# Zero products in TensorE's head, contiguous first loads, score reads that keep their maximum, and a new order of steps

**Profiler page.** One profiled execution on the slowest core, in us unless ns is written; L12 is line 12 of the kernel. 1 busy time (PEld: TensorE's weight loads), 2 busy tenths in 40 slices (PEclk: granted clock), 3 DMA queues, 4 the chain that ended last, 5 costly groups with the idle time before them and its releaser, 6 DMA issues.

```text
span 513.8 us, 6729 instructions; the slowest of 8 cores (511.2 to 513.8 us)
## 1 busy us (share of the span) xinstructions
PE 488.4 (95%) x2595; PEld 403.9 (79%) x2595; DVE 425.2 (83%) x472; ACT 349.9 (68%) x420; POOL 73.3 (14%) x78
## 2 busy tenths in 40 slices
PE   2799999999999999999997999999999999999995
PEld 2797888778878877897975698787888877888884
DVE  1588989968999998999999988487753888989895
ACT  4677586594774754875568996657656688777774
POOL 0111003333337253124100000000000000000000
PEclk9799999999999999999999999999999999999999
DMA  8962876428615924596699879569988999999931
GB/s 187 339 204 91 253 239 212 165 82 231 199 63 178 265 49 165 174 185 241 217 243 278 300 224 310 165 205 311 289 300 263 320 339 339 336 345 341 345 113 42
DMA packets 18672, 117.47 MB, mean 229 GB/s; under 512 B 2192, under 2 KB 2640, under 8 KB 5968
## 3 DMA queue, kind: packets, MB, share of 16 engines
q1 hardware_dynamic: 18496, 116.77, 72.6%
q10 hardware_dynamic: 144, 0.26, 0.1%
HBM read 116.47 MB, written 0.56 MB: 228 GB/s over the span
## 4 chain that ended last, share of the span: by engine, by line
PE 88%; DVE 4%; DMA 3%; ACT 2%; issue 1%; SPq 0%; DVEq 0%; ACTq 0%
PE ps L383 25%; PE ps L387 25%; PE ps L386 24%; PE ps L697 2%; DMA ring<-mem_dram 2%; PE ps L741 2%; DMA con<-con_dram 2%; PE ps L717 1%; PE ps L711 1%; PE ps L860 1%; PE ps L875 1%; PE ps L802 1%; ACT w_hi L359 1%; PE ps L964 1%; PE ps L945 1%
## 5 line engine op out<-in xcount | busy, mean ns | idle before, releaser
L365 DVE TENSOR_TENSOR ring<-ring,w_hi 128x2048 fp32r<-128x2048 f32 x68 | 158.0, 2330 | 16.1 <-ACT w_hi L359 15.8
L359 ACT ACTIVATE w_hi<-ring 128x2048 fp32r<-128x2048 f32 x68 | 130.4, 1920 | 27.4 <-PE ps L387 21.2
L383 PE MATMUL ps<-tokens,w_hi 128*128 128x512 f32 (+2 forms) x288 | 102.8, 357 | 0.0
L386 PE MATMUL ps<-tokens,w_hi 128*128 128x512 f32 (+2 forms) x288 | 99.0, 344 | 0.0
L1252 ACT ACTIVATE work<-ps 128x512 f32<-128x512 f32 (+3 forms) x88 | 47.8, 554 | 70.7 <-PE ps L387 36.3
L387 PE MATMUL ps<-tokens,ring 128*128 128x512 f32 (+2 forms) x256 | 90.3, 353 | 0.0
L2103 DVE SCALAR_TENSOR_TENSOR work<-work,taps,work 128x512 f32<-128x512 f32 (+1 forms) x96 | 75.4, 790 | 4.8 <-ACT work L1252 1.5
L383 PE MATMUL ps<-w_hi,work 128*128 128x512 f32 (+1 forms) x166 | 66.1, 398 | 1.1 <-DVE work L2005 1.0
L387 PE MATMUL ps<-w_hi,work 128*128 128x512 f32 (+1 forms) x166 | 64.8, 391 | 0.0
L383 PEld LDWEIGHTS ps<-tokens,w_hi 128*128 128x128 f32 x288 | 55.3, 192 | 8.0 <-issue 2.0
L386 PEld LDWEIGHTS ps<-tokens,w_hi 128*128 128x128 f32 x288 | 55.3, 192 | 7.2 <-issue 1.2
(11 more groups left out here) (212 smaller groups left out, 816.8 us busy)
## 6 DMA issues: line engine op xcount, KB each, us to landing
ring<-w_all_dram SPq DMA_DIRECT2D x68, 1024.0 KB, 9.3
late<-w_all_dram SPq DMA_DIRECT2D x15, 1024.0 KB, 11.4
tokens<-w_all_dram SPq DMA_DIRECT2D x11, 1024.0 KB, 17.8
work<-sums_dram SPq DMA_DIRECT2D x8, 512.0 KB, 10.3
work<-w_all_dram SPq DMA_DIRECT2D x4, 1024.0 KB, 16.7
work<-x_all_dram SPq DMA_DIRECT2D x4, 512.0 KB, 8.0
ring<-w_all_dram SPq DMA_DIRECT2D x2, 512.0 KB, 11.4
late<-g_ssm_dram SPq DMA_DIRECT2D x1, 1024.0 KB, 10.4
```

Of the source, the lines that this page charges most:

```text
L359: act.activation(m.w_hi[:, u % NR_HI], m.raw[SLOT[u]], ACT.Copy).then_inc(sem["w_hi_ready"], 1)
L365: dve.tensor_tensor(m.w_lo[SLOT[u]], m.raw[SLOT[u]], m.w_hi[:, u % NR_HI].bitcast(F32), ALU.subtract).then_inc(sem["w_lo_dve"], 1)
L383: mm = pe.matmul(out, l_hi, r_hi, start=start, stop=False)
L386: pe.matmul(out, l_hi, r_lo, start=False, stop=False)
```

**Timings so far.**

- median of 3 runs: 517.09 us (515.94 to 526.03)
- the profiled execution's own time: 515.54 us
- its span, slowest core: 513.8 us
- spans of the 8 cores: 511.2 to 513.8 us
- PE busy: 488.4 us (95%)
- DVE busy: 425.2 us (83%)
- ACT busy: 349.9 us (68%)
- POOL busy: 73.3 us (14%)
- chain that ended last: PE 88%, DVE 4%, DMA 3%, ACT 2%, issue 1%

**Reference program.**

```python
u = rms_norm(x, g_mix);  q, k, v, z, xBC, dt, gates = split(u @ w_in)
# branch A: windowed attention, 16 heads of 64, keys within 128 tokens
s = q @ k.T / 8 - slope[head] * |t - s|                 # -inf outside the window
m = max(max(s), sink[head]);  p = exp(s - m)
a = (p / (sum(p) + exp(sink[head] - m))) @ v
# branch B: depthwise conv of 5 taps on xBC, SiLU, forward and backward Mamba-2 scans
y = rms_norm((y_fwd + y_bwd + d_skip * xs) * silu(z), g_ssm)
x = x + (sigmoid(gA) * (a @ W_A) + sigmoid(gB) * (y @ W_B)) @ W_out
x = x + cross_attention(x, mem)                          # 4 heads, 256 memory tokens
x = x + (silu(h_gate) * h_up) @ W_down                   # hidden width 2816
out = rms_norm(x, g_final)
```

**Change tried.**

- Twelve matmuls of a zeroed tile go ahead of the first turn of tokens, and eleven more behind the second one. Their result is not used.
- The host lays the tokens out chunk after chunk, and the first unit as two blocks, so that each of these loads reads one contiguous block of 512 KB. The unit's first half is loaded ahead of the last chunk of tokens instead of behind it, its second half behind.
- The low part of the first half moves from behind the tokens' splits on VectorE into them; the first projection is that of tile 0, ahead of the turns of chunks 2 and 3.
- GpSimd divides the queries by the head's slope, so that a score read is `(score - distance) * slope` with an accumulated maximum that begins at the sink. The reductions and the maximum with the sink go.
- Nearly all lists of steps get a new order.

```diff
-NR = R_SINK + HEADS
+R_STEEP = R_SINK + HEADS
+NR = R_STEEP + HEADS
+def slope(n):
+    return 2.0 ** (-8.0 * (head_at(n) + 1) / HEADS)
...
     def first_half():
-        sp.dma_start(m.raw[0][:, 0:D], dram["w_all"][0:P, 0:D]).then_inc(sem["first_landed"], 16)
+        sp.dma_start(m.raw[0][:, 0:D], dram["w_all"][0:P // 2, :].rearrange("a (b c) -> (a b) c", c=D)).then_inc(sem["first_landed"], 16)
...
             if u == 0:
-                src, dst = src[:, D:], dst[:, D:]
+                src, dst = dram["w_all"][P // 2:P, :].rearrange("a (b c) -> (a b) c", c=D), dst[:, D:]
...
     def tokens(s):
-        sp.dma_start(m.x_tm[:, s], dram["x_all"][:, s * D:(s + 1) * D]).then_inc(x_landed[s], 16)
+        sp.dma_start(m.x_tm[:, s], dram["x_all"][s * P:(s + 1) * P, :]).then_inc(x_landed[s], 16)
...
     load_identity()
+    tokens(2)
     load_token_gain()
-    tokens(2)
+    first_half()
+    tokens(3)
     unit("x", 0, 0)
+    unit("x", 0, 1)
     load_taps()
-    tokens(3)
-    first_half()
-    unit("x", 0, 1)
...
+    def idle_products(n):
+        pe.wait_ge(sem["zeros"], 1)
+        for _ in range(n):
+            pe.matmul(ps[:, TURNED_BANKS[1][1], 0:P], m.zs[:, 0:P], m.zs[:, P:2 * P], start=True, stop=True)
...
     def turn_query(n):
-        pe.wait_ge(sem["proj_read"], RES["q", n] + 1)
+        pe.wait_ge(sem["q_scaled"], n + 1)
...
+    idle_products(12)
     turn_tokens(0)
     turn_tokens(1)
+    idle_products(11)
+    project_early(0, 0)
     turn_tokens(2)
+    turn_tokens(3)
     project_early(1, 0)
-    turn_tokens(3)
-    project_early(0, 0)
     project_early(0, 1)
     project_early(1, 1)
...
+    def scale_query(n):
+        if n == 0:
+            pool.wait_ge(sem["rows_landed"], 16)
+        pool.wait_ge(sem["proj_read"], RES["q", n] + 1)
+        q, at = heads(m.q_tm[:, n * BANK:(n + 1) * BANK]), R_STEEP + n * HALF_HEADS
+        pool.tensor_tensor(q, q, bc(m.rows[:, at:at + HALF_HEADS], HD), ALU.mult).then_inc(sem["q_scaled"], 1)
...
+    def zeros():
+        pool.memset(m.zs[:, 0:2 * P], 0.0).then_inc(sem["zeros"], 1)
...
     def read_score(n):
         dve.wait_ge(sem["s_done"], n + 1)
-        head = head_at(n)
-        dve.scalar_tensor_tensor(m.s_att[:, n // HALF_HEADS, n % HALF_HEADS], m.con[:, CON_DIST:CON_DIST + KEYS],
-                                 -2.0 ** (-8.0 * (head + 1) / HEADS), ps[:, 4 + n % 2, 0:KEYS], ALU.mult,
-                                 ALU.add).then_inc(sem["s_read"], 1)
+        it, i = divmod(n, HALF_HEADS)
+        dve.tensor_tensor_reduce(m.s_att[:, it, i], ps[:, 4 + n % 2, 0:KEYS], m.con[:, CON_DIST:CON_DIST + KEYS], slope(n),
+                                 m.rows[:, R_SINK + n:R_SINK + n + 1], ALU.subtract, ALU.max,
+                                 m.st_att[:, it, MAX, i:i + 1]).then_inc(sem["s_read"], 1)
     def maxima(it, part):
...
         dve.wait_ge(sem["s_read"], 4 * n + 4)
-        dve.tensor_reduce(t[:, MAX], m.s_att[:, it, h], AX.X, ALU.max).then_inc(sem["stat"], 1)
-        dve.wait_ge(sem["stat"], 2 * n + 1)
-        dve.tensor_tensor(t[:, MAX], t[:, MAX], sink, ALU.max).then_inc(sem["stat"], 1)
-        dve.wait_ge(sem["stat"], 2 * n + 2)
...
     rest_tokens(0, 0)
     rest_tokens(0, 1)
+    rest_tokens(0, 2)
     scale_tokens(2)
-    rest_tokens(0, 2)
+    first_low()
     rest_tokens(0, 3)
...
     scale_tokens(3)
-    first_low()
...
+    unit[UNITS[0]] = unit[UNITS[0]].reshape(P, 2, D).transpose(1, 0, 2).reshape(P, UW)
...
-            "x_all": x.reshape(SLOTS, P, D)[chunks].transpose(1, 0, 2).reshape(P, SLOTS * D),
+            "x_all": x.reshape(SLOTS, P, D)[chunks].reshape(SLOTS * P, D),
```

More of the change, by code:

```diff
@@ L508, in sync_program @@
     unit("z", 0, 0)
-    load_reach()
     unit("z", 0, 1)
     unit("x", 1, 0)
+    unit("bc", 1)
     unit("x", 1, 1)
-    unit("bc", 1)
-    load_branch_gain()
     unit("z", 1, 0)
@@ L524, in sync_program @@
     unit("bc", 2)
+    unit("z", 2, 1)
     unit("z", 2, 0)
-    unit("z", 2, 1)
+    unit("x", 3, 0)
+    load_sums(2)
     unit("wb", 1, 0)
-    unit("x", 3, 0)
     unit("x", 3, 1)
@@ L531, in sync_program @@
     unit("bc", 3)
-    load_sums(2)
     unit("z", 3, 1)
     unit("z", 3, 0)
+    unit("wb", 2, 0)
     unit("k")
-    unit("wb", 2, 0)
-    unit("wb", 2, 1)
     load_sums(3)
     unit("v")
+    unit("wb", 2, 1)
     unit("gate", 0, 0)
+    unit("gate", 0, 1)
     unit("gate", 1, 0)
-    unit("gate", 0, 1)
     unit("gate", 1, 1)
+    load_memory_gain()
     unit("gate", 2, 0)
@@ L1570, in scalar_program @@
     high_tokens(1, 4)
+    unit("x", 0, 1)
     high_tokens(1, 5)
     high_tokens(1, 6)
-    unit("x", 0, 1)
     high_tokens(1, 7)
     read_tile(0, 0)
-    high_step_weights()
     unit("q", 0, 0)
@@ L1579, in scalar_program @@
     silu(0, 0)
+    high_step_weights()
+    unit("q", 0, 1)
     read_tile(0, 2)
-    silu(0, 1)
-    unit("q", 0, 1)
+    unit("q", 1, 0)
     read_tile(0, 3)
-    unit("q", 1, 0)
+    unit("q", 1, 1)
     copy_step_rows()
     rates()
-    unit("q", 1, 1)
     read_query(0)
@@ L1590, in scalar_program @@
     magnitudes()
+    silu(0, 1)
+    silu(0, 2)
+    read_turned(0, 0)
+    read_query(1)
     unit("z", 0, 0)
-    read_query(1)
     unit("z", 0, 1)
+    silu(0, 3)
     read_tile(0, 4)
-    read_turned(0, 0)
+    unit("x", 1, 0)
+    read_turned_query(0)
+    read_turned(0, 1)
     read_tile(0, 5)
[L1597 to L1603, removed]
     read_turned(0, 2)
-    silu(0, 4)
-    unit("bc", 1)
-    read_tile(1, 0)
     read_turned(0, 3)
     sum_decays()
+    read_z(0)
+    silu(0, 4)
+    unit("x", 1, 1)
+    read_tile(1, 0)
+    keep_own(0)
+    read_turned(0, 4)
+    unit("bc", 1)
+    read_tile(1, 1)
+    read_states(0, 0)
+    unit("z", 1, 0)
+    silu(0, 5)
     read_turned_query(1)
[L1611 to L1614, removed]
     read_tile(1, 2)
     silu(1, 0)
-    read_states(0, 0)
-    silu(1, 1)
     read_tile(1, 3)
     unit("z", 1, 1)
-    keep_own(0)
-    silu(1, 2)
     read_turned(1, 0)
+    silu(1, 1)
+    decay(0)
     read_states(0, 1)
-    decay(0)
-    silu(1, 3)
     read_tile(1, 4)
     read_turned(1, 1)
-    unit("x", 2, 0)
+    silu(1, 2)
+    silu(1, 3)
     read_turned(1, 2)
     read_tile(1, 5)
+    unit("x", 2, 0)
     unit("wb", 0, 0)
@@ L1637, in scalar_program @@
     read_tile(2, 0)
+    keep_own(1)
     high_y(0)
+    read_turned(1, 4)
     unit("wb", 0, 1)
@@ L1653, in scalar_program @@
     read_tile(2, 4)
+    read_states(1, 1)
+    y_squares(0)
     read_turned(2, 0)
+    unit("x", 3, 0)
     read_turned(2, 1)
     silu(2, 2)
-    read_states(1, 1)
     silu(2, 3)
-    y_squares(0)
     read_turned(2, 2)
-    unit("x", 3, 0)
-    read_turned(2, 3)
-    silu(2, 4)
     read_tile(2, 5)
     unit("wb", 1, 0)
+    silu(2, 4)
     read_z(2)
-    read_turned(2, 4)
     unit("x", 3, 1)
+    decay(2)
+    read_turned(2, 3)
+    high_y(1)
+    keep_own(2)
     read_tile(3, 0)
-    high_y(1)
-    read_states(2, 0)
     read_tile(3, 1)
     y_squares(1)
+    read_turned(2, 4)
     unit("wb", 1, 1)
+    read_states(2, 0)
+    unit("bc", 3)
     silu(2, 5)
@@ L1677, in scalar_program @@
     read_tile(3, 2)
+    read_tile(3, 3)
+    read_states(2, 1)
+    unit("z", 3, 0)
+    unit("z", 3, 1)
+    read_tile(3, 4)
     silu(3, 1)
-    keep_own(2)
-    unit("bc", 3)
     read_turned(3, 0)
-    read_tile(3, 3)
-    decay(2)
-    unit("z", 3, 0)
     silu(3, 2)
-    read_tile(3, 4)
-    unit("z", 3, 1)
+    read_turned(3, 1)
+    read_tile(3, 5)
     unit("k")
-    read_turned(3, 1)
-    read_states(2, 1)
     silu(3, 3)
+    read_turned(3, 2)
+    read_turned(3, 3)
+    read_z(3)
     unit("wb", 2, 0)
+    high_y(2)
     silu(3, 4)
-    read_turned(3, 2)
-    read_tile(3, 5)
-    read_turned(3, 3)
     unit("wb", 2, 1)
-    read_z(3)
-    keep_own(3)
-    high_y(2)
+    silu(3, 5)
     read_turned(3, 4)
     read_key(0)
+    keep_own(3)
+    unit("v")
     read_states(3, 0)
[L1704 to L1708, removed]
     decay(3)
     read_key(1)
+    unit("gate", 0, 0)
     unit("gate", 0, 1)
+    y_squares(2)
     read_value(0)
+    read_states(3, 1)
+    unit("gate", 1, 0)
     read_value(1)
-    unit("gate", 1, 0)
     unit("gate", 1, 1)
+    read_gate(0)
     unit("gate", 2, 0)
+    unit("gate", 2, 1)
     y_squares(3)
-    unit("gate", 2, 1)
-    read_gate(0)
+    unit("gate", 3, 0)
+    high_y(3)
     read_gate(1)
-    high_y(3)
-    unit("gate", 3, 0)
+    branch_root()
     memory_squares(0)
@@ L1725, in scalar_program @@
     memory_root()
+    unit("gate", 3, 1)
     exponents(0, 0)
@@ L1769, in scalar_program @@
     high_turned("merged", 0)
+    unit("wo", 2)
     high_turned("merged", 1)
-    unit("wo", 2)
     unit("wo", 3)
@@ L1775, in scalar_program @@
     unit("wq", 0)
+    unit("wq", 1)
+    high_turned("cross", 0)
     resid_squares(1)
-    unit("wq", 1)
-    resid_root(1)
-    high_turned("cross", 0)
     read_values(1)
@@ L1943, in gpsimd_program @@
     pad(0, 3)
+    scale_query(0)
+    scale_query(1)
     pad(0, 4)
```

(169 more changed lines are left out.)

352 lines of the change are left out of this document (175 added, 177 removed).

**Outcome.** The kernel now needs 0.83% less time.

The changed kernel took 511.99 us (median of 4 executions, 511.78 to 531.47); the kernel before, executed once more beside it, 521.04 us (median of 4, 515.94 to 526.03). Executions in which the chip held some cores at a lower granted clock are left out of every ratio here (two of the four of before), and in experiments 1 to 4, which had no others, the traces of undisturbed cores, up to where they were held so, stand in for the whole time. The ratio is 0.9917, 95% interval 0.9892 to 0.9942: 0.8% faster, 4.3 us of the 516 that undisturbed executions of before take.

What follows compares the result with a forecast made beforehand. The prediction took TensorE to bound the kernel after the head, leaving the head and a few gaps to win: 517.1 - 4 (head) - 2 (middle) = about 511 us, set at 510.5 as faster earlier runs stand near 516; range 505.5 to 514.5.

Steps and rivals of the forecast that it cites:

- TensorE sets the time behind the head, so what the head gains is kept: Behind the head: TensorE is saturated through most later stretches, so the head's gain of about 4 us carries through.
- Head, 4 us: Start of the kernel: full clock, an earlier low half of the weights and contiguous loads together save about 4 us.
- 2.5 us for the first product at full clock: First projection: zero products in the gap let its matmuls, at half clock for about 5 us, run at full clock.
- 1.1 us for its low half on VectorE: First projection's weights: VectorE needs 1.22 us for the low half where GpSimd took 2.36, saving 1.1 us.
- +0.5 to -2 us for the loads: Head: contiguous tokens and first unit may land sooner, the second tile's half later on GpSimd; together +0.5 to -2 us.
- Middle, 2 us, from cheaper reads: 270 to 290 us: dropping four maxima frees VectorE; of 3.7 us of TensorE gaps, 2 us are won.
- VectorE's busy share of 9.86 in 10 us: 280 to 290 us: VectorE is busy 9.86 us while TensorE works 7.57 of 10 us.
- an accumulating read costs the same: Score reads on VectorE: a read with accumulated maximum was assumed to cost the same as the old one, 0.55 us.
- the 7 us that the four reductions took: Score stretch on VectorE: four maxima of 1.74 us each go, 7 us of its time.
- New order elsewhere: 0, give or take 2: Outside head and middle: the new order moves saturated work, so it changes the time by 0, give or take 2 us.
- The query scale on GpSimd, put at 0: The query scale and the turn waiting for it lie behind other queued products, so they cost 0.
- The way to the other side: Clock drops after first zeros, accumulating read over twice 0.55 us, new waits in projections: 520 us; slower by over 2% 0.03.

Runs made afterwards that it cites:

- experiments 1 to 4: Changed kernel without zeros (head end 30.0 us), with old loads (30.1), with old score reads (21.6 us lost at 360); third: kernel before plus zeros (last product 506.5).
- another kernel that has the same old head: Changed kernel with the head, loads and layout of the kernel before, without zeros; new lists and reads kept: 513.69 us, ratio 0.9956.

**Why the prediction was right in its direction and too large.**

**The main cause.** The kernel became 0.8% faster (ratio 0.9917, 0.9892 to 0.9942), 4.3 us, in two places. TensorE loses 2.0 us less in the head, up to the fourth early product, and 2.0 us less in the middle, the stretch from about 265 to 310 us where scores, the tokens of the memory and weights meet on VectorE. The larger part by the whole times is the new order of steps behind the head, on top of the new score reads: with the new head and the new reads but the old order behind them the kernel took 0.9977 of before (0.9966 to 0.9988), with all of it 0.9917, so the order gives 0.6%, 3.1 us. With the old head and everything else new it took 0.9956 (0.9940 to 0.9972), so the head gives about 0.4%, 2.0 us; this interval and that of the whole change just touch. The profiled executions give the same two halves with other weights, as the half clock in the head and in the middle lasts longer in some executions than in others. The forecast was about 6 us, 4 in the head and 2 in the middle; the head's term was twice too large.

**TensorE sets the time behind the head, so what the head gains is kept.** Mostly right. In the changed kernel it holds: with the old head TensorE ran 1.1 us behind at the head's end and 1.1 us behind at the last product. With the new head and the old order behind it 1.7 of 2.1 us were kept. But when the zero products alone were put into the kernel before, they brought the head 1.8 us forward, and at the last product nothing of it was left (506.5 us on the two cores whose trace can be used to the end, against 506.6). The lead went in the middle: three of four cores then ran at half clock for 6.8 us and lost 5.7 to 6.0 us there, the fourth, without a drop, 4.2, as before.

**Head, 4 us.** This is the term that was mis-sized; it measured 2.0 us against the kernel before, and 1.1 us against another kernel that has the same old head, where the half clock ended sooner. The prediction added 2.5 us for the first product at full clock, 1.1 us for its low half on VectorE, and +0.5 to -2 us for the loads. The first product's 24 matmuls, from the start of the first to that of the last, fell from 4.6 to 2.8 us (medians of eight cores; 5.1 to 2.8 on the slowest cores), 1.8 us and not 2.5, as on some cores the half clock had ended within them before. The product starts 1.55 us sooner (15.76 against 17.31). The step that failed was to add these and take nothing off for what moved behind the product: the turns (transposes on TensorE) of two chunks, 1.9 us where one chunk's stood, and a wait of 0.3 us for the second product's half of the weights on GpSimd. From the product's last matmul to the next product it is 2.3 us instead of 1.0. That is 1.55 + 1.8 - 1.35 = 2.0 us. The kernels with single parts say the same: the zeros alone in the kernel before brought the head's end 1.8 us forward, and in the other kernel with the old head 0.8; the new order with its loads, without the zeros, ended the head 1.4 us before the one old head and 0.4 before the other; both together 2.0 and 1.1. Zeros and new order win the same time. The contiguous loads, with the old ones put back alone, were worth 1.0 us at the start of the first product and 0.7 at the head's end, but against the kernel before the first chunk was ready only 0.1 us sooner (5.2 against 5.3) and the third 0.4 us: they are inside the 2.0, not on top.

**Why zeros do it at all.** The granted clock was 0.50 for TensorE at 18 to 20 us before, after a stretch in which it had worked 0.57 of 2 us. With eleven zero products in that gap it was 1.00 from about 13 us on (core 2). Without the zeros TensorE stood still in the changed kernel from 12.6 to 16.1 us (core 3), and its clock fell to 0.50 at 16.0: 4.3 us for the 24 matmuls instead of 2.8. The Trainium skill (TensorE: Matmul & The Clock Gate, Part 1) says that the default is the lower clock and that activity releases it. The trace agrees, as the first zero products ran at 0.22 us a row and the turns at 19 us at 0.12. The twelve zeros ahead of the first turn didn't hold the clock through the 2 us wait behind them: the first turn began at full pace, 0.11 us a row, but the clock fell to 0.50 at 9.5 us and came back at 12.9 on the slowest core. The two groups of zeros were not tried apart, so what the twelve are worth is open.

**Middle, 2 us, from cheaper reads.** The size was right (4.3 us lost before, 2.3 after), partly by luck, as the cause was only half of it. Among cores whose clock stayed full the middle lost 4.2 us before and 1.6 after. The new reads with the old order left it at 4.5 to 4.8, no better than before: VectorE, freed of the reductions, stood 2.0 and 1.8 us waiting for scores. The new order with the old reads brought it to 3.0 (two cores), and the two together to 1.6. So the order gives 1.2 us alone, the reads nothing alone and 1.4 us more once the order is there. The step that failed was to take VectorE's busy share of 9.86 in 10 us for a limit by its work, where what counted first was which step stood ahead of which. That an accumulating read costs the same was nearly right: 612 + 82 ns, which overlap, so that reads follow each other in 0.54 us against 0.47. Sixteen of them give back 1.1 of the 7 us that the four reductions took.

**New order elsewhere: 0, give or take 2.** Wrong by its place in the sum more than by its size: outside of the middle the order is worth nothing in the traces, but the middle's gain doesn't come without it. Which of its steps does it is open. The earlier load of the memory's gain was put back alone: the loss in the middle was 2.7 us instead of 2.3, and the memory's tokens landed 6.6 us after their issue instead of 6.5 (medians), so it is little or none of it. The query scale on GpSimd, put at 0, did cost nothing on the slowest core: behind the head no wait of TensorE there is ended by GpSimd.

**The way to the other side** had one true part: the clock did fall after the first zeros, on six of eight cores. It cost little, since the projection had not begun. The accumulating read didn't double.

**What to carry to other kernels.**

Two cures for one loss don't add: ask of each what is left for it once the other is in, and subtract what a step pulled forward pushes behind itself. A busy share near one doesn't make an engine's work the limit of a stretch; follow what stands ahead of the awaited step in its list, and expect a cheaper instruction in an unchanged list to turn into idle time there. Time won early counts only if every later stretch is bound by the same engine, and a lead can come to a place where a clock that drops after waits takes it back. Read a landing or a start over all cores: on one core it can differ from the median by more than the change does.

**What the runs showed of the hardware.**

- Two short waits of TensorE in mid-kernel can cost twice. On core 2 of the changed kernel it waited 0.7 and 0.9 us, then its clock dropped to half for 3.4 us at 279 us, and it needed 61.8 us for 250 matmuls (the 950th to the 1,200th of the 2,058 of its products) where the six cores without the drop, with waits of 0.7 and 0.7 us, needed 60.1: 1.7 us, half of the drop's length. With the old order of steps a drop of 3.4 us cost at most 0.3 us (4.5, 4.5 and 4.8 us lost in the middle, against 4.5 to 4.8 without one). Whether a core gets a drop differs between cores of one execution with nearly the same waits.
- The granted clock reads 1.00 where the trace has no entry yet. Without the zeros, core 2 shows 1.00 at 16 to 18 us, yet 11 matmuls in 2 us, the pace of the rows at 0.50; at 20 to 22 us it has 21:

```profile
16.00:18.00 2.00, 2.00 (x11) 2.00 (x11) 1.56 (x4) 1.19 (x2) 0.74 (x1) 1.00 0.90 304
...
20.00:22.00 2.00, 2.00 (x21) 2.00 (x20) 0.33 (x1) 0.84 (x3) 0.00 (x0) 1.00 0.99 338
```

- 512 KB of tokens as one contiguous block let ScalarE begin at 5.2 us (4.7 to 6.2 on the eight cores), as rows of 4 KB out of rows of 16 KB at 6.6 us (5.6 to 7.4), with the same order of loads; the third chunk was ready at 10.4 and 11.2 us. In the four kernels that load such rows in the old order the first chunk began at 5.3 to 5.8 us in the median, so most of the difference hangs on the order.
